# Weight loads queued at buffer release, half-length phase tables, x and y moved in pieces, in a hybrid decoder layer on eight cores

## The edit

- All FFN weight blocks form one list (`weight_order`). A load is put into GpSimd's queue where a buffer is released, three blocks ahead of its use and across the borders of stages (`Feed`), no longer where its block is first used.
- Phase tables cover 256 steps instead of 512 and serve both halves; two pairs of states are made in one round, 8 rounds instead of 16, with two phase buffers. The state that half 0 leaves is turned by the phase of 256 steps (`turn`, `stI`) and starts the scans of half 1.
- x of tiles 2 to 4 is loaded in five pieces, one at every second group of the first FFN, each behind that group's matmuls, instead of at the start.
- y of each tile is stored in four parts of two channel blocks. The last tiles go in the order 4, 2, 3 instead of 2, 3, 4.
- Five down blocks of the last stage (`last_weights`) are loaded one at every fourth group instead of all at once ahead of the norm of that stage. The loads of the sample caches are put two steps later.

```diff
+class Feed:
+    def issue(self, waits=()):
+        if self.nxt < len(self.items):
+            src, n = self.items[self.nxt]
+            self.nxt += 1
+            self.ready.append(self.ring.load(src, n, waits))
+    def take(self):
+        return self.ready.pop(0)
+    def release(self, i, tok):
+        self.ring.release(i, tok)
+        self.issue()
...
-        for ti in range(1, 5):
-            t0, n = TT[ti]
-            tk = P.dma('sp', self.xT[:, :, t0:t0 + n], d["xT"][:, :, t0:t0 + n], self.slot("d_x%d" % ti),
-                       waits=[tx[3], w_first[1]] if ti == 1 else [self.tok_x[(0, ti - 1)]])
+        self.feed = Feed(self.fring, self.weight_order())
+        self.feed.issue(waits=[tx[1]])
+        t1 = P.dma('sp', self.xT[:, :, 512:1024], d["xT"][:, :, 512:1024], self.slot("d_x1"), waits=[tx[3], self.feed.ready[0][1]])
+        self.feed.issue(waits=[tx[3]])
+        self.feed.issue(waits=[tx[3]])
...
+        xrest = [(ti, k0, 4) for ti in (2, 3) for k0 in (0, 4)] + [(4, 0, 8)]
         for st, h, us in self.ffn(0, 0, pre={2: lambda: self.norm_now(0, 1, 7)}):
             self.slot_no += 1
+            if self.slot_no % 2 == 0 and xrest:
+                self.load_rest(*xrest.pop(0))
...
         for st, h, us in self.ffn(1, 1, last=True):
             self.slot_no += 1
+            if self.slot_no % 4 == 0 and len(self.w_last) < NOWN:
+                self.last_weights(len(self.w_last))
...
+    def load_rest(self, ti, k0, nk):
+        t0, n = TT[ti]
+        tk = self.P.dma('sp', self.xT[:, k0:k0 + nk, t0:t0 + n], self.dram["xT"][:, k0:k0 + nk, t0:t0 + n],
+                        self.slot("d_x%d%d" % (ti, k0)), waits=[self.h_read])
...
     def final_tile(self, ti, bank):
-        yield from self.norm_fin(3, ti, bank, final=True)
-        tk = self.P.dma('sp', self.dram["yT"][:, :, t0:t0 + n], self.xT[:, :, t0:t0 + n], self.slot("d_out%d" % ti), ...)
+        for c in self.norm_fin(3, ti, bank, final=True):
+            if c is not None:
+                kc += 1
+                if kc % 2 == 0:
+                    tk = self.P.dma('sp', self.dram["yT"][:, kc - 2:kc, t0:t0 + n], self.xT[:, kc - 2:kc, t0:t0 + n], sl, ...)
+            yield c
...
     def ffn(self, f, half, pre=None, last=False):
-                        wts[jj] = self.fring.load(wgu[h * NJH + jj].rearrange("p g k n -> p (g k n)"), 2048)
+                    wts[jj] = self.feed.take()
...
+                self.h_read = t_u
                 if left[jj] == 0:
-                    self.fring.release(wi, t_u)
+                    self.feed.release(wi, t_u)
...
     def down_last(self, tok_a):
-        for k, ti in enumerate(tiles):
+        for k, ti in enumerate((4, 2, 3)):
...
     def ssm(self, half):
-            tab_tok[pr] = P.dma('sp', tab[b], self.tabd[pr][:, :, HN * half:HN * half + HN], tab_sl[b], ...)
+            tab_tok[pr] = P.dma('sp', tab[b], self.tabd[pr // 2][:, pr % 2, :, :], tab_sl[b], ...)
...
     def sample_attention(self):
         fr = [self.ssm_end] + self.tok_y[3]
+        yield None
+        yield None
         t_k = P.dma('pool', cKT, d["cKT"], self.slot("d_ckt"), waits=fr)
         t_v = P.dma('pool', cV, d["cV"], self.slot("d_cv"), waits=fr)
-        yield None
...
     def tabs_gen(self):
-        for pr in range(16):
-            o = out[pr % 2]
-            t = self.tt(ph, jota, self.phi2[:, pr:pr + 1].to_broadcast([128, 512]), ALU.mult, waits=[t_j, self.t_phi, ph_rd], eng='pool')
-            yield 0.0
+        for it in range(8):
+            o, p = out[it % 2], ph[it % 2]
+            t = self.tt(p, jota.unsqueeze(1).to_broadcast([128, 2, HN]), self.phi2[:, 2 * it:2 * it + 2].unsqueeze(2).to_broadcast([128, 2, HN]),
+                        ALU.mult, waits=[t_j, self.t_phi, ph_rd[it % 2]], eng='pool')
+            yield None
```

More of the change, by code:

```diff
@@ L26 @@
 HN = 256
+NOWN = 5
 EPS = 1e-6
@@ L128, in release, with __init__ @@
         self.free[i] = [tok]
+class Feed:
+    def __init__(self, ring, items):
+        self.ring = ring
+        self.items = items
+        self.nxt = 0
+        self.ready = []
+    def issue(self, waits=()):
[8 more added lines that the diff above has]
+        self.issue()
 class Stream:
@@ L236, in io @@
         self.scr = self.nc.dram_tensor("scr_f", [8, 2, 256], F32).ap()
-        self.tabd = self.nc.dram_tensor("scr_tab", [16, 128, 2, 512], F32).ap()
+        self.tabd = self.nc.dram_tensor("scr_tab", [8, 128, 2, 2, HN], F32).ap()
     def alloc(self):
@@ L257, in alloc @@
         self.stW = sb("stW_s", [128, 16, 2], F32)
+        self.stI = sb("stI_s", [128, 2, 16], F32)
+        self.turn = sb("turn_s", [128, 2, 16], F32)
         self.XbL = sb("XbL_s", [128, 16, 2], BF16)
@@ L341, in build @@
         self.x_first = tx
-        w_first = self.fring.load(d["wgu1"][0].rearrange("p g k n -> p (g k n)"), 2048, waits=[tx[1]])
-        self.w_pre = {(0, 0): w_first}
-        for ti in range(1, 5):
-            t0, n = TT[ti]
-            tk = P.dma('sp', self.xT[:, :, t0:t0 + n], d["xT"][:, :, t0:t0 + n], self.slot("d_x%d" % ti),
-                       waits=[tx[3], w_first[1]] if ti == 1 else [self.tok_x[(0, ti - 1)]])
-            for kc in range(KC):
-                self.tok_x[(kc, ti)] = tk
+        self.feed = Feed(self.fring, self.weight_order())
+        self.feed.issue(waits=[tx[1]])
+        t1 = P.dma('sp', self.xT[:, :, 512:1024], d["xT"][:, :, 512:1024], self.slot("d_x1"), waits=[tx[3], self.feed.ready[0][1]])
+        for kc in range(KC):
+            self.tok_x[(kc, 1)] = t1
+        self.feed.issue(waits=[tx[3]])
+        self.feed.issue(waits=[tx[3]])
         self.norm_now(0, 0, 6)
+        xrest = [(ti, k0, 4) for ti in (2, 3) for k0 in (0, 4)] + [(4, 0, 8)]
         setup = Stream(self.setup_gen(), 0.75)
@@ L452, in mixed, with weight_order @@
         tail.drain()
+    def weight_order(self):
+        d = self.dram
+        items = []
+        for f, half in ((0, 0), (0, 1), (1, 0), (1, 1)):
+            wgu, wd = d["wgu%d" % (f + 1)], d["wd%d" % (f + 1)]
+            for h in range(2):
+                items += [(wgu[h * NJH + jj].rearrange("p g k n -> p (g k n)"), 2048) for jj in range(NJH)]
+                own = NOWN if (f, half, h) == (1, 1, 1) else 0
+                items += [(wd[h, c].rearrange("p j n -> p (j n)"), NJH * 128) for c in range(own, KC)]
+        return items
+    def load_rest(self, ti, k0, nk):
+        t0, n = TT[ti]
+        tk = self.P.dma('sp', self.xT[:, k0:k0 + nk, t0:t0 + n], self.dram["xT"][:, k0:k0 + nk, t0:t0 + n],
+                        self.slot("d_x%d%d" % (ti, k0)), waits=[self.h_read])
+        for kc in range(k0, k0 + nk):
+            self.tok_x[(kc, ti)] = tk
     def norm_now(self, gi, ti, bank):
@@ L508, in final_tile @@
         t0, n = TT[ti]
-        yield from self.norm_fin(3, ti, bank, final=True)
-        tk = self.P.dma('sp', self.dram["yT"][:, :, t0:t0 + n], self.xT[:, :, t0:t0 + n], self.slot("d_out%d" % ti),
-                        waits=[self.tok_x[(kc, ti)] for kc in range(KC)])
+        sl = self.slot("d_out%d" % ti)
+        kc = 0
+        for c in self.norm_fin(3, ti, bank, final=True):
+            if c is not None:
+                kc += 1
+                if kc % 2 == 0:
+                    tk = self.P.dma('sp', self.dram["yT"][:, kc - 2:kc, t0:t0 + n], self.xT[:, kc - 2:kc, t0:t0 + n], sl,
+                                    waits=[self.tok_x[(kc - 1, ti)]])
+            yield c
         self.out_toks.append(tk)
     def ffn(self, f, half, pre=None, last=False):
-        d = self.dram
-        wgu, wd = d["wgu%d" % (f + 1)], d["wd%d" % (f + 1)]
         tiles = HALF[half]
@@ L554, in ffn @@
                 left[jj] -= 1
+                self.h_read = t_u
                 if left[jj] == 0:
-                    self.fring.release(wi, t_u)
+                    self.feed.release(wi, t_u)
                 yield 'g', h, 16 * n / 2400.0 + 0.04
-            self.h_read = t_u
             if h == 1:
@@ L563, in ffn @@
             if last and h == 1:
-                yield from self.down_last(wd, tok_a, tiles)
+                yield from self.down_last(tok_a)
                 return
             for c in range(KC):
-                wv, t_w, wi = self.fring.load(wd[h, c].rearrange("p j n -> p (j n)"), NJH * 128)
+                wv, t_w, wi = self.feed.take()
+                wv = wv[:, 0:NJH * 128]
                 wv3 = wv.rearrange("p (j n) -> p j n", j=NJH)
@@ L575, in ffn @@
                     yield 'd', h, NJH * TT[ti][1] / 2400.0 + 0.03
-                self.fring.release(wi, t_y)
+                self.feed.release(wi, t_y)
             for a in pend:
@@ L590, in down_group, with down_last @@
         return t_y
-    def down_last(self, wd, tok_a, tiles):
-        P = self.P
+    def down_last(self, tok_a):
         chunks = []
         for c in range(KC):
[L597 to L601, removed]
+            wv, t_w = self.w_last[c] if c < NOWN else self.feed.take()[0:2]
```

(55 more changed lines are left out.)

## The computation

```python
def macaron_half_ffn(x, g, wg, wu, wd):
    h = rmsnorm(x, g)
    return x + 0.5 * ((jax.nn.silu(h @ wg) * (h @ wu)) @ wd)

y = macaron_half_ffn(y, *ffn1)                       # D_MODEL 1024, D_FF 2816
q, k, v, u = split_projection(rmsnorm(y, mix_norm), w_in)
attn = swa(q, k, v, rel_bias, sinks)                 # window 128; samples read a K/V cache
ssm, s_re, s_im = s5_block(u, x0, *ssm_w)            # 32 groups x 64 complex states
y = y + jnp.concatenate([attn, ssm], axis=-1) @ w_out
y = macaron_half_ffn(y, *ffn2)
y = rmsnorm(y, final_norm)
```

## Baseline

| | us |
|---|---|
| median of 3 runs (lowest to highest) | 1450.74 (1449.92 to 1525.37) |
| the profiled execution: its time, its span on the slowest core | 1447.72, 1446.2 |
| TensorE (PE) busy in that span | 1259.5 (87%) |
| VectorE (DVE), ScalarE (ACT), GpSimd (POOL) busy | 673.6, 409.0, 133.9 |

### Profiler output for the unedited kernel

One profiled execution on the slowest core, in us unless ns is written; L12 is line 12 of the kernel. 1 busy time (PEld: TensorE's weight loads), 2 busy tenths in 40 slices (PEclk: granted clock), 3 DMA queues, 4 the chain that ended last, 5 costly groups with the idle time before them and its releaser, 6 DMA issues.

```text
span 1446.2 us, 21485 instructions; the slowest of 8 cores (1430.1 to 1446.2 us)
## 1 busy us (share of the span) xinstructions
PE 1259.5 (87%) x7678; PEld 580.6 (40%) x7678; DVE 673.6 (47%) x1404; ACT 409.0 (28%) x707; POOL 133.9 (9%) x216
## 2 busy tenths in 40 slices
PE   4862789699899999999899999999959869989996
PEld 1321234244354434444334544334424424444443
DVE  3232565465517745863244147568813353222225
ACT  2241344016321243223233212442224332101123
POOL 2010121102000000000120000000010100000000
PEclk9887899899999999999999999999979989999998
DMA  7726566235534333442372534244342267344413
GB/s 169 177 46 133 111 154 153 52 55 78 65 59 96 75 58 67 88 82 48 59 84 37 82 66 82 48 80 83 75 84 45 45 110 188 60 68 73 73 30 124
DMA packets 73255, 121.53 MB, mean 84 GB/s; under 512 B 26360, under 2 KB 40344, under 8 KB 73120
## 3 DMA queue, kind: packets, MB, share of 16 engines
q0 software_dynamic: 43632, 80.79, 35.1%
q1 hardware_dynamic: 29520, 39.38, 8.8%
HBM read 183.39 MB, written 19.56 MB: 140 GB/s over the span
## 4 chain that ended last, share of the span: by engine, by line
PE 68%; DMA 12%; DVE 9%; issue 5%; ACT 2%; SPq 2%; POOL 1%; DVEq 0%; ACTq 0%; POOLq 0%
PE ps L180 62%; PE psy L180 5%; DMA wf<-wgu 5%; DMA xT_s<-xT 4%; DMA wf<-wd 3%; SPq L81 2%; DVE mix_s L187 1%; DVE hA_s L187 1%; DVE xT_s L190 1%; ACT L184 1%; DVE hB_s L190 1%; DMA scr_tab<-hB_s 1%; DVE mix_s L190 1%; ACT rt_s L184 1%; DVE hB_s L187 1%
## 5 line engine op out<-in xcount | busy, mean ns | idle before, releaser
L180 PE MATMUL ps<-hA_s,wf 128*128 128x512 bf16 x1408 | 335.0, 398 | 74.8 <-DMA wf<-wgu 63.2
L180 PE MATMUL ps<-hB_s,wf 128*128 128x512 bf16 (+1 forms) x2112 | 334.0, 319 | 20.4 <-DVE hB_s L190 13.0
L180 PE MATMUL ps<-aT_s,wf 128*128 128x512 bf16 (+1 forms) x1595 | 310.7, 350 | 39.8 <-DMA wf<-wd 24.7
L184 ACT ACTIVATE sg_s<-ps 128x512 f32<-128x512 f32 (+2 forms) x284 | 148.7, 536 | 575.7 <-PE ps L180 509.9
L187 DVE TENSOR_TENSOR aT_s<-ps,sg_s 128x512 bf16<-128x512 f32 (+1 forms) x220 | 130.1, 595 | 376.7 <-PE ps L180 291.6
L180 PEld LDWEIGHTS ps<-hA_s,wf 128*128 128x128 bf16 x1408 | 140.5, 101 | 264.0 <-issue 118.4
L180 PEld LDWEIGHTS ps<-hB_s,wf 128*128 128x128 bf16 x2112 | 159.2, 98 | 191.7 <-issue 31.1
L190 DVE SCALAR_TENSOR_TENSOR xT_s<-ps,xT_s 128x512 f32<-128x512 f32 (+1 forms) x200 | 116.5, 595 | 248.3 <-PE ps L180 248.0
L180 PEld LDWEIGHTS ps<-aT_s,wf 128*128 128x128 bf16 x1595 | 135.0, 99 | 204.8 <-issue 66.8
L81 POOL DMA_DIRECT2D wf<-wgu x88 | 47.0, 535 | 537.8 <-PE ps L180 524.3
L180 PE MATMUL ps<-mix_s,wm_s 128*128 128x512 bf16 (+1 forms) x360 | 68.5, 342 | 4.9 <-DVE xT_s L190 3.6
(11 more groups left out here) (161 smaller groups left out, 788.9 us busy)
## 6 DMA issues: line engine op xcount, KB each, us to landing
wf<-wgu POOLq DMA_DIRECT2D x88, 512.0 KB, 6.2
wf<-wd POOLq DMA_DIRECT2D x59, 352.0 KB, 4.8
scr_tab<-hB_s SPq DMA_DIRECT2D x16, 512.0 KB, 5.5
yT<-xT_s SPq DMA_DIRECT2D x4, 2048.0 KB, 7.9
xT_s<-xT SPq DMA_DIRECT2D x3, 2048.0 KB, 14.0
hA_s<-scr_tab SPq DMA_DIRECT2D x16, 256.0 KB, 4.1
wm_s<-wout POOLq DMA_DIRECT2D x16, 256.0 KB, 3.7
hB_s<-scr_tab SPq DMA_DIRECT2D x16, 256.0 KB, 3.5
```

What stands on the lines that cost most here:

```text
L180: return self.P.op('pe', lambda e: e.matmul(out, lhsT, rhs, start=start, stop=stop, skip_group_check=skip), waits=waits, signal=signal)
L184: return self.P.op('act', lambda e: e.activation(out=out, in_=in_, func=func, **kw), waits=waits)
```

## A guess before measuring

TensorE was taken to bound the kernel, busy 1259.5 of 1446.2 us, so only its idle time could be won. Terms 12 + 12 + 5 + 30 + 5 = 64 us off 1450.7 gave 1387 us, 8 in 10 between 1358 and 1420.

## Measured

The kernel now needs 3.3% less time.

The changed kernel takes 1403.18 us in the median against 1450.33 us for the kernel before on the same chip: 47.2 us less, a ratio of 0.9673 (95% interval 0.9639 to 0.9707). It is faster by more than 2%. One execution of each kernel ran in a slower state of the chip (1525.37 us before, 1465.34 changed); such executions count in the medians of this document, and its ratios leave them out. The gain is three quarters of what was forecast, and it lies almost wholly in the first stage.

What follows compares the result with a forecast made beforehand.

Steps and rivals of the forecast that it cites:

- The cause: FFN weight loads, 92.4 us of TensorE waits: late because GpSimd, issuing in order, stands at other instructions placed ahead of them.
- The head: First FFN stage, largest and least certain item: some 48 us of gate/up waits, 30 counted, plus 5 between 250 and 300.
- 30 of the gate/up waits: First FFN stage: of 67.7 us of gate/up waits, some 48 belong here after the mixed stages' 20; 30 counted.
- 5 of the 13 us: Stretch 250 to 300 us: 13 us of TensorE work lacking, of which 5 counted as gain.
- the loads alone would not free TensorE: Longest wait, 30.4 us, ends a chain through a 10.8 us phase-table store; ScalarE stands there too, and the SiLUs.
- the earlier setup loads and the halved table work: Head: setup loads no longer behind the last x transfer, ended at 61.8; half the table work and its stores gone.
- The mixed stages: Both mixed stages: 12 us for a down block, 12 for the stages' starts, 5 for other down waits.
- 12 for a down block behind the sample caches: A 16.2 us down-block wait, its load leaving only at 1059.7 behind the sample caches' loads, should go; 12 counted.
- 12 for the starts of the two mixers: Stretches 350 to 400 and 700 to 800 lack 7.2 and 12.7 us of TensorE work; 12 of these 20 counted.
- 5 for other down blocks: The other waits for down blocks, 8.5 us, give 5.
- its way to slower: Loads waiting for TensorE hold projection and phase work on GpSimd, head's stall moves, output-projection loads wait: about 1483 us; slower 0.04.
- The last stores: Stores at the kernel's end: counted as no gain.

## Review

### Why the prediction was right on the direction and a third too high on the gain

**The cause.** The prediction said that the FFN's weight loads come late because GpSimd issues them in order and stands at other instructions ahead of them, and that a load queued at the release of its buffer escapes that. This was right, and it is the main cause of the measured outcome: put alone into the old kernel, the new order of the loads took 49.8 us off (1448.51 to 1398.67 us), against 47.2 us for the whole change. The waits for FFN weights fell from 92.4 to 4.3 us in the changed kernel.

**The head: right in size by luck, wrong in its reasons.** The prediction counted 35 us for the first FFN stage (30 of the gate/up waits, and 5 of the 13 us in which TensorE stood between 250 and 300 us), and the stage lost 36.6. It took 20 of the 67.7 us of gate/up waits to lie in the two mixers; the waits of core 1 have 7.0 there and 60.7 in this stage. The 13 us, too, are one of these waits, so the 5 were added to a sum that held them already. And it said that the loads alone would not free TensorE there, since ScalarE stood waiting for a phase-table store and held the SiLUs; the earlier setup loads and the halved table work were to help. In fact the order of the loads alone, put into the old kernel, made that stage 38.9 us shorter, and the stall of ScalarE stayed and even grew (on the mean of the cores 25.4 us before, 28.0 with the order alone, 29.9 in the changed kernel): the longest wait of TensorE, 30.4 us for a weight block before, is 25.3 us for a SiLU in the changed kernel. What was won lies around the stall. Before, the weight load stood on GpSimd behind a phase product that waited for ScalarE (core 1):

```profile
141.96 1.04 POOL L187 TENSOR_TENSOR hB_s<-hB_s,phi_s 128x512 int32<-128x512 int32 x1 [31.36 <-ACT hB_s L184]
142.94 0.55 POOL L81 DMA_DIRECT2D wf<-wgu  x1
```

So after ScalarE was free again, TensorE started 9.1 us later before (140.5 to 149.6) and 2.7 us later now (137.6 to 140.3), because its weights were there; and waits of 9.1 and 13.0 us for weights elsewhere in the stage went.

**The setup was not earlier.** The prediction had the setup loads leave sooner, since they no longer stand behind all of x. On the mean of the cores they left SyncE 3.2 us sooner (51.5 instead of 54.7), but ScalarE had the last of them 3.7 us later (71.1 instead of 67.3). On core 1 they left 10 us sooner and gained 0.9:

```profile
69.88 2.23 DMA mix_s<-sinks
```

```profile
63.65 7.58 DMA mix_s<-sinks
```

These are pieces of the chain of waits of core 1, before and after (start, us). Pieces of x and weight loads ran beside the load in the changed kernel; it took 7.58 us instead of 2.23 and ended at 71.2 instead of 72.1. With x put back to the start the changed kernel took 1404.5 us, with the full tables put back 1407.2: neither part carries the result. What holds ScalarE is the place of the table stores in SyncE's queue, behind 34 small loads. With the stores issued by ScalarE instead, the changed kernel took 1387.9 us instead of 1403.2.

**The mixed stages: the step that failed.** Here the prediction counted 29 us: 12 for a down block behind the sample caches, 12 for the starts of the two mixers, 5 for other down blocks. The first mixer stayed at 389.4 us (389.7 before), the second won 8.4 and the last stage gave 3.5 back, so 5 of 29 came. The removed waits were real: on the mean of the cores TensorE waited 33.4 us for FFN weights in the two mixers before, and none after. But the sum put nothing in their place, though the prediction had named the replacement as its way to slower: loads that wait for TensorE hold the projection weights behind them on GpSimd. Waits for projection weights rose from 0.5 to 21.2 us. In the first mixer alone 11.1 us of waits for FFN weights went, and 8.8 us for projection weights and 2.6 us more for SiLUs came. On the slowest core the matmuls on `wglu` and `wout` also took 75.7 us instead of 68.5. In the second mixer of the changed kernel, core 1, GpSimd and then TensorE:

```profile
1035.87 0.53 POOL L82 DMA_DIRECT2D wf<-wd  x1 [7.32 <-PE ps L204]
1036.39 0.54 POOL L82 DMA_DIRECT2D wm_s<-wglu  x1
1052.20 0.53 POOL L82 DMA_DIRECT2D wf<-wd  x1 [15.28 <-PE ps L204]
```

```profile
1035.82 1.89 PE L204 MATMUL ps<-aT_s,wf 128*128 128x512 bf16 x8
1042.94 3.57 PE L204 MATMUL ps<-mix_s,wm_s 128*128 128x512 bf16 x8 [5.24 <-DMA wm_s<-wglu]
1046.31 2.98 PE L204 MATMUL psy<-mix_s,wm_s 128*128 128x512 bf16 x8
```

The load of `wglu` leaves right behind an FFN load that had to wait for TensorE to release a buffer, and TensorE needs it 1.3 us later. With the loads put back to their use in the changed kernel this stage took 403.2 us instead of 410.5, and the waits for projection weights fell to 1.6 us over the run (mean of the cores); with the new order put alone into the old kernel they rose to 14.2. That the new order causes these waits is shown; how much of the 7.3 us is this, and how much other shifts of order, is not.

**The parts overlap.** The queue order alone brings 49.8 us; all the rest without it brings 30.9 (1450.46 to 1419.53 us); the moved cache and block loads alone bring 10.5. The changed kernel, with all of it, brings 47.2. Two moves that each take the second mixer to 404 us leave it at 410.5 together. The traces show a part of the 6.3 us: in that stage TensorE waits 12.4 us for projection weights in the changed kernel, 5.9 with the queue order alone (and 2.1 for the caches), and 2.5 with the caches and blocks moved alone (and 7.8 for FFN weights). Why these loads come later still when both moves are made was not tried.

**The last stores.** They were counted as nothing. From the last FFN matmul to the end of the span core 1 takes 12.9 us before and 12.6 after; the stores in parts and the order 4, 2, 3 of the last tiles were not tried alone.

### What to carry to other kernels

A queue that issues in order turns every wait in it into a wait for all that stands behind (here a fill that waited 23.8 us held three loads whose buffers were free), so the place of a load in its issuer's order matters as much as the buffers that it has: put the loads of the engine that bounds the kernel ahead of side work whose wait is long. The same order then holds back the side work's own loads, so price the waits that take the place of those removed before adding the sum up. When a change has several parts, try the strongest one alone: here it was worth the whole.

### What the runs showed of the hardware

A short wait of TensorE can cost more than its length. The stretches around the 5.2 us wait in the second mixer of the changed kernel, core 1 (us, then busy time of PE, PEld, DVE, ACT, POOL, the granted clock, DMA share, GB/s):

```profile
1037.50:1043.00 5.50, 0.26 (x2) 0.09 (x2) 0.69 (x1) 0.00 (x0) 0.00 (x0) 0.88 0.81 155
1043.00:1049.00 6.00, 6.00 (x16) 2.13 (x17) 0.00 (x0) 3.23 (x4) 0.00 (x0) 0.54 0.00 0
1049.00:1054.00 5.00, 5.00 (x25) 2.26 (x24) 2.23 (x4) 1.84 (x4) 0.53 (x1) 1.00 0.12 8
```

After TensorE had been idle, the granted clock was 0.54 for 6 us, close to the lower of its two levels (1.2 GHz), and then 1.00 again. Two groups of 8 matmuls took 3.57 and 2.98 us there, where such a group took 1.89 just before the wait, so the wait cost 2.8 us more than itself. The Trainium skill, page "TensorE: Matmul & The Clock Gate", section "What's actually happening", says that the clock has two states and is set by how busy the engine has been; these rows agree.

The small loads ahead of the table stores took SyncE 0.5 to 0.7 us each to issue (32 of them 16.15 us in the kernel before, core 1, 20.05 in the changed one, core 0, and 22.30 with the stores issued by ScalarE, core 1), so with two cache copies they were 21 us of queue in the changed kernel. The store of 512 KB that stood behind them then took 12.2 us to land, where the median of the page is 4.4.
